# A transformer block with experts: eight later adaLN weight chunks in another order among the w_in chunks

### What is the reference?

```python
mod = silu(c) @ w_ada + b_ada                      # (1, 6 * 1024)
sh1, sc1, gt1, sh2, sc2, gt2 = split(mod, 6)
h = rmsnorm(x, g_pre_mix) * (1 + sc1) + sh1
z = h @ w_in                                       # 5632 columns: q, k, v | u | gates
q, k = rope(q), rope(k)
o = diff_attention(q, k, v, lam)                   # 8 heads
y_a = rmsnorm(o, g_subln) * 0.8 @ w_proj_a
y_b = multiscale_pool(u, w_pool, pool_scale) @ w_proj_b
mixed = (gate_a * y_a + gate_b * y_b) @ w_out
x = x + gt1 * rmsnorm(mixed, g_post_mix)
h = rmsnorm(x, g_pre_ffn) * (1 + sc2) + sh2
f = moe(h)                                         # top 4 of 32 experts
x = x + gt2 * rmsnorm(f, g_post_ffn)
```

### Which lines change?

The list that places the later adaLN chunks goes from one, one, two, two, two behind w_in chunks 2 to 6 to one, one, one, two, three. Of the three behind chunk 6, the first two have their products at once; the third has its product behind the pooling products and the spreading of the first, and ScalarE copies its row behind the pooling copies. VectorE's program is not edited; through `AFTER` it uses one row behind chunk 5's quarters, two behind chunk 6's, and three behind the first three quarters of chunk 7. The list of chunks, and so the order of the loads, follows from `AFTER`.

```diff
-AFTER = {2: [0], 3: [1], 4: [2, 3], 5: [4, 5], 6: [6, 7]}
+AFTER = {2: [0], 3: [1], 4: [2], 5: [3, 4], 6: [5, 6, 7]}
 EARLY = [c for b in range(Z_EARLY) for c in [("in", b)] + [("ada", ADA_LATER[f]) for f in AFTER.get(b, [])]]
...
 # TensorE, at the end of w_in chunk c
-                for f in AFTER.get(c, []):
+                for f in AFTER.get(c, [])[:2]:
                     later(f)
...
 # TensorE, behind the pooling products
-            for f in AFTER[Z_EARLY - 1]:
+            first, *rest = AFTER[Z_EARLY - 1]
+            spread_later(first)
+            later(rest[-1])
+            for f in rest:
                 spread_later(f)
...
 # ScalarE, at the end of w_in chunk b
-                for f in AFTER.get(b, []):
+                for f in AFTER.get(b, [])[:2]:
                     later_row(f)
...
             for j in range(2):
                 act.wait_ge(pool_done, j + 1)
                 copy(dT[:, 2 * j:2 * j + 2, :], bank(4 + j)[:, :]).then_inc(pool_copied, 1)
+            later_row(AFTER[Z_EARLY - 1][-1])
```

### Where does the old version spend its time?

How to read it: one execution, slowest core, us unless ns; L and a number is a source line. 1 busy time by engine, 2 the same in 40 slices (tenths; PEclk the granted TensorE clock), 3 DMA queues, 4 the chain that set the end, 5 groups by cost and what they waited for, 6 DMA issues and landing times.

```text
span 1377.0 us, 20215 instructions
## 1 busy us (share of the span) xinstructions
PE 1236.1 (90%) x7507; PEld 535.6 (39%) x7508; DVE 367.1 (27%) x904; ACT 306.0 (22%) x644; POOL 29.8 (2%) x27
## 2 busy tenths in 40 slices
PE   4898999978999888888899999999888888888996
PEld 1775676634433222322243343433222322232342
DVE  2544577573121111111112112112111111111113
ACT  1434465221211111111121121121111111111111
POOL 0007000000000000000000000000000000000000
PEclk8899999988999999999999999999999999999998
DMA  8989733660799999999989974999999999999794
GB/s 328 370 290 341 283 128 130 225 206 1 286 409 410 410 410 410 410 409 410 410 305 410 410 287 177 411 410 410 410 410 409 410 409 410 410 410 410 289 410 186
DMA packets 138016, 470.40 MB, mean 342 GB/s; under 512 B 9021, under 2 KB 9610, under 8 KB 137866
## 3 DMA queue, kind: packets, MB, share of 16 engines
q1 hardware_dynamic: 137466, 468.41, 87.5%
q10 hardware_dynamic: 528, 1.70, 0.3%
HBM read 469.04 MB, written 1.05 MB: 341 GB/s over the span
## 4 chain that ended last, share of the span: by engine, by line
PE 41%; DMA 32%; SPq 19%; DVE 4%; issue 3%; ACT 1%; DVEq 0%; ACTq 0%
DMA ring<-in_w_exp_dram 28%; PE ps L840 23%; SPq L473 18%; PE pss L603 2%; PE pss L605 2%; PE pss L604 2%; DMA ring<-in_w_ada_dram 2%; PE ps L832 2%; DMA ring<-in_w_in_dram 1%; PE pss L871 1%; PE ps L603 1%; PE pss L770 1%; PE ps L605 1%; PE ps L604 1%; DMA qk<-in_g_post_ffn_dram 1%
## 5 line engine op out<-in xcount | busy, mean ns | idle before, releaser
L840 PE MATMUL ps<-ring,xe 128*64 128x512 f32 x2368 | 546.8, 598 | 53.2 <-DMA ring<-in_w_exp_dram 50.6
L840 PEld LDWEIGHTS ps<-ring,xe 128*64 128x64 f32 x2368 | 156.9, 136 | 383.1 <-issue 228.5
L840 PE MATMUL ps<-ring,aT 128*64 128x512 f32 x1184 | 274.4, 598 | 27.0 <-DMA ring<-in_w_exp_dram 26.5
L1592 DVE TENSOR_SCALAR zg<-ps 128x256 f32<-128x256 f32 x74 | 31.4, 425 | 514.9 <-PE ps L840 514.9
L840 PEld LDWEIGHTS ps<-ring,aT 128*64 128x64 f32 x1184 | 79.7, 136 | 188.4 <-issue 142.7
L1148 ACT ACTIVATE sg<-zg 128x256 f32<-128x256 f32 x74 | 30.9, 417 | 410.0 <-DVE zg L1592 410.0
L1611 DVE SCALAR_TENSOR_TENSOR ye_lo<-ps,wslot,ye_hi 128x512 fp32r<-128x512 f32 x37 | 27.8, 751 | 320.6 <-ACT ye_hi L1169 320.6
L964 ACT ACTIVATE aT<-ps 128x256 f32<-128x256 f32 x74 | 28.4, 383 | 282.8 <-PE ps L862 282.8
L1267 DVE TENSOR_TENSOR p_lo<-ring,p_hi 128x1024 fp32r<-128x1024 f32 x52 | 68.3, 1322 | 56.4 <-ACT p_hi L964 56.2
L603 PE MATMUL pss<-p_hi,hT_hi 128*128 128x512 f32 x144 | 59.5, 413 | 10.5 <-DVE p_lo L1267 10.5
L964 ACT ACTIVATE p_hi<-ring 128x1024 fp32r<-128x1024 f32 x52 | 54.5, 1060 | 59.2 <-PE pss L605 33.8
(11 more groups left out here) (231 smaller groups left out, 896.3 us busy)
## 6 DMA issues: line engine op xcount, KB each, us to landing
ring<-in_w_exp_dram SPq DMA_DIRECT2D x384, 1024.0 KB, 18.2
ring<-in_w_ada_dram SPq DMA_DIRECT2D x12, 2048.0 KB, 10.3
ring<-in_w_in_dram SPq DMA_DIRECT2D x11, 2048.0 KB, 11.1
ring<-in_w_proj_a_dram SPq DMA_DIRECT2D x2, 2048.0 KB, 8.5
ring<-in_w_out_dram SPq DMA_DIRECT2D x2, 2048.0 KB, 8.3
ring<-in_w_proj_b_dram SPq DMA_DIRECT2D x1, 2048.0 KB, 7.4
x<-in_x_dram SPq DMA_DIRECT2D x2, 512.0 KB, 10.1
gt<-in_b_ada_dram SPq DMA_DIRECT2D x2, 512.0 KB, 12.2
```

What stands on the lines that cost most here:

```text
L840: last = nc.tensor.matmul(bank(b)[tile * SLOTS:(tile + 1) * SLOTS, :], lhs, rhs[:, cols + tile * COLS:cols + (tile + 1) * COLS], start=sta ...
```

### How fast was the old version?

| what | value |
|---|---|
| time, median of 3 runs | 1378.27 us (1378.13 to 1378.68) |
| the profiled execution, its own time | 1378.9 us |
| its span | 1377.0 us |
| TensorE matmul busy | 1236.1 us (90%) |
| VectorE, ScalarE busy | 367.1 us (27%), 306.0 us (22%) |
| HBM read and written over the span | 341 GB/s |
| adaLN chunk loads: 12 of 2 MB, median from issue to landing | 10.3 us |
| w_in chunk loads: 11 of 2 MB, median from issue to landing | 11.1 us |
| 110 to 140 us: TensorE busy, granted clock | 26.65 of 30 us, 0.94 |
| 140 to 170 us: TensorE busy, granted clock | 29.69 of 30 us, 1.00 |

### What was predicted before the run?

TensorE, fed by 2 MB chunks through a three-slot ring, was taken to set the pace; a 0.7 us later loop plus 2.0 us for the clock gave +2.7 us: 1381.0 us, 8 times in 10 between 1378.7 and 1383.5.

### What happened to the run time?

The edit cost 0.51% of the run time.

| what | before | after |
|---|---|---|
| time, median of 5 runs of each | 1378.13 us (1376.89 to 1378.68) | 1385.95 us (1381.38 to 1386.93) |
| ratio, after over before | | 1.0051 (95% interval 1.0031 to 1.0070) |
| the same two kernels compared again, 23 and 8 runs | 1377.43 us | 1383.12 us, ratio 1.0039 (1.0026 to 1.0052) |
| the profiled execution, its own time and span | 1378.9 and 1377.0 us | 1381.38 and 1379.5 us |

The change makes the kernel about 0.4 to 0.5% slower. The profiled execution after is the fastest of its five, and so the two traces differ by 2.5 us only.

A forecast was written before the change was run, and what follows sets the result against it.

The forecast's parts named there:

- The give-back behind chunk 6: TensorE behind w_in chunk 6: chunk 7 lands near 148, TensorE idles some 7.5 us, attention loop's first transpose 0.7 us later.
- The clock fell in the hole: TensorE's clock falls after the idle behind the pooling, as before chunk 6, adding about 2 us.
- the gain of the front: At w_in chunks 5 and 6: waits of 1.2 and 3.35 us and some 1.8 us of slow matmuls go.
- slow matmuls: First matmuls of w_in chunk 6, at the lower clock after its wait; some 1.8 us expected to go.
- one adaLN chunk less ahead of w_in chunks 5 and 6: Order of loads: this was to remove both chunks' waits, with chunk 6 ending near 138.1 instead of 147.0.

### Why the time rose by more than twice the forecast

The main cause of the rise is a hole of 7.2 us in TensorE's work, which comes from the place of the eighth adaLN chunk: third behind w_in chunk 6, where only the pooling products (3.7 us) stand between the two products ahead of it and its own. Its product waits for VectorE's use of an earlier row (row 5), this stands behind the splits of w_in chunk 7, and they wait for a load that is issued late. With the eighth chunk left out altogether the changed kernel took 1372.8 instead of 1383.1 us, 10.3 us less, though the chunk's product and spreading take only 2.8 us. That run leaves out a 2 MB load too; but the chain of waits of the changed kernel runs through the hole, and the hole and the slow clock behind it make 7.2 + 1.4 = 8.6 us. What the rest of the change gave, 1.8 us net of the work left out, is smaller than the other 7.5 us.

The forecast was 2.7 us slower; the medians were 5.7 us slower (7.8 us in the comparison with fewer runs).

- **The give-back behind chunk 6 came as forecast in its steps.** The prediction said that w_in chunk 7's load would be issued near 139.9 and land near 148 us, that the splits would end near 152.7, that row 5 would be used by 153.4, and that TensorE would idle some 7.5 us. The trace has 140.63, 148.6 and 153.2 us, a use of row 5 from 153.15 to 153.8 us, and a wait of 7.19 us, ended by that use. That the times of day agree within 1 us is partly luck: this execution was 1.4 us ahead before the change acts, which hides as much of what the front failed to give.
- **The clock fell in the hole, as forecast, and this is small.** The granted clock was 0.5 (1.2 GHz) from about 150 to 157 us, which made the last product 3.24 us long. With 28 unused matmuls in the hole it stayed at 1.00 (2.4 GHz), the product took 1.92 us, and the time was 1383.6 us, no lower than without them. The idea that the clock's fall is the cause was tested so and fell; 1.4 us of it can stand, where the forecast had 2.0.
- **The step that failed is the gain of the front.** The prediction took 6.4 us for it: the waits ahead of w_in chunks 5 (1.2 us) and 6 (3.35 us) gone, and 1.8 us of slow matmuls with them. The first wait went. The second only fell to 1.76 us, and to 2.0 to 2.5 us in six other traces with the same front, so the two waits gave 2.8 us in the changed kernel's trace. TensorE was ready for chunk 6 5.2 us sooner (122.2 instead of 127.4 us; one adaLN product and one spreading less on the way, the first wait gone, and the 1.4 us), while the first split of chunk 6 was done 6.8 us sooner (123.8 instead of 130.6 us); only the difference, 1.6 us, came off the wait.
- **Why chunk 6 was still late.** The prediction counted one adaLN chunk less ahead of w_in chunks 5 and 6. Between these two, however, two adaLN chunks stand in both lists. The load of chunk 6 waits for the last split of chunk 5, whose rounding ScalarE does behind a copy that waits for TensorE's own transposes within chunk 5. Lines of the chain of waits from there, before and then after:

```profile
112.00 0.45 PE ps L566 x4
...
114.12 1.26 DVE p_lo L1267
115.40 11.21 DMA ring<-in_w_in_dram
...
127.79 2.78 DVE p_lo L1267
```

```profile
107.68 0.45 PE ps L566 x4
...
109.80 2.10 DVE p_lo L1271
111.92 9.11 DMA ring<-in_w_in_dram
...
122.20 1.59 DVE p_lo L1271
```

  From the transposes to the first product of chunk 6 it took 130.71 - 112.00 = 18.7 us before and 123.93 - 107.68 = 16.3 us after, while TensorE's own work in between takes 15.4 and 14.5 us. So the wait could fall only by what the load and the splits became shorter; bringing chunk 5 forward brings both ends of this stretch forward. One split became longer, the last of chunk 5, with 2.09 us (109.80 to 111.89) and not the 1.23 us of a split elsewhere; GpSimd ran beside it:

```profile
108.67 2.14 POOL L1650 TENSOR_TENSOR gates<-gates,b1p 32x1024 f32<-32x1024 f32 x1
```

  No run took GpSimd's work away, so its share (0.9 us of the issue, by the difference of the two durations) is read from the trace and not shown by a run; nor did a run move chunk 6's load alone.
- **The slow matmuls came back in some executions.** In the changed kernel's trace the clock held at 1.00 from 120 to 136 us; in the traces with the hole filled and without the eighth chunk, which have the same front, it fell to half after waits of 2.47 and 2.39 us. The forecast counted its 1.8 us as a sure gain.
- **The sum with the mended term.** The forecast was +2.7 us with 6.4 us of gain in front. With 2.8 us measured for the waits, and between 0 and 1.8 us for the clock, it is +4.5 to +6.3 us; the second comparison of before and after measured +5.7 us, and the first +7.8 us.
- **Why the first pair of traces seemed to bear the forecast out.** Their spans differ by 2.5 us, and the first transpose of the attention loop came 2.7 us later (167.70 instead of 165.01 us), just what was forecast. But the granted clock averaged 0.81 over the first 46 us in the kernel before and 0.93 in the changed one, and the changed kernel reached the product behind w_in chunk 4 1.4 us sooner with the same work. From there to the second scores of the attention loop it lost 4.5 us, and 4.9 us in a second trace of it.

That stretch, from the product behind w_in chunk 4 to the second scores, sets all traces side by side without the early clock:

| kernel | the stretch, us | median time, us (ratio to before) |
|---|---|---|
| before | 56.85 | 1377.4 |
| changed, two traces | 61.38, 61.78 | 1383.1 (1.0039) |
| unused matmuls in the hole | 62.26 | 1383.6 (1.0036) |
| row 5 used ahead of the splits | 58.33 | 1382.1 (1.0026) |
| eighth chunk loaded behind w_in chunk 7 | 61.01 | 1381.4 (1.0020) |
| both of these edits | 60.51 | 1381.3 (1.0020) |
| without the eighth chunk | 52.13 | 1372.8 (0.9966) |

The two kernels with the other load order ran on another chip, where the kernel before took 1378.4 us.

Can the hole be mended by order alone? Three runs say only in part. With row 5 used ahead of the splits the waits shrank to 3.3 us in all, and the time was 1382.1 us (ratio to before 1.0026). With the eighth chunk loaded behind w_in chunk 7, row 5 was used 4.3 us earlier, but the product then waited 6.13 us for its own load, which took 12.25 us beside chunk 8's and the gain vectors': ratio 1.0020. With both it was 1.0020 again. So the wait has two candidates close behind one another, the use of row 5 and the chunk's own load, and taking one away hands the hole to the other. All three stay slower than before. By the times the three cannot be ranked; in the traces using row 5 first shortened the stretch most, by 3 us.

Single executions spread more than these gains: 1374.4 to 1381.5 us for the kernel before on one chip, 1380.6 to 1386.0 us for the changed one. Part of it is seen. Behind the routing the clock is at half in every trace, and it came back near 322 to 325 us in the traces with executions of 1378.9 to 1381.8 us, but at 333 to 334 us in the two at 1383.7 and 1384.7 us (the clock from 320 to 330 us was 0.75 to 0.89 in the first and 0.50 in the second). The same work there took 31.3 to 31.7 us in the first and 35.8 to 36.2 us in the second. Why the clock comes back later in some executions stays open, and no trace was had of one at 1386 us.

The Trainium skill, "TensorE: Matmul & The Clock Gate", section "What's actually happening", says that the number of slow matmuls at a kernel's start differs from run to run of one kernel. These traces agree: the granted clock was 0.78 to 0.93 over the same first 46 us. The same section advises against fitting a count of slow matmuls; the difference of two kernels, read from the spans of one trace of each, was off here by 3 us of 5.7.

### What carries over to other kernels?

When a load is moved forward in a ring of slots, follow both ends: when the slot's former content is released, and when the consumer will get there; here both hung on the same earlier chunk, so the consumer came forward with the load, and more than half of the wait stayed. Work put last in a queue of small steps (load, product, copy, spread, use) must be covered by other work at every step; 3.7 us of pooling did not cover a chain that starts with an 8 us load. And before a 0.3% difference between two traces is believed, compare a stretch that the change does not touch, ahead of it and behind it.

### What did the runs show of the hardware?

- A VectorE subtraction of two SBUF tensors, 128x1024, took 1.23 us alone and 1.25 to 3.15 us when it started inside a GpSimd instruction. The one started at 109.80 us, inside a GpSimd instruction that ran until 110.81 us (108.67 + 2.14), ended 1.1 us after that, about its own length; the four of w_in chunk 6 did the same (1.58 to 3.15 us long). By the Trainium skill, "SBUF — State Buffer", section "🔬 SBUF: two separate sides", a VectorE instruction with two SBUF inputs and a GpSimd instruction that reads SBUF exclude each other, and the later waits for the whole of the earlier one; this trace agrees.
- Ahead of w_in chunk 6, waits of 2.39 and 2.47 us were followed by the half-speed clock, and waits of 1.76 to 2.18 us in five other traces of the same front were not.
- Behind the routing the granted clock stayed at half until about 322 to 325 us in five traces of these kernels and until 333 to 334 us in two others, on the same work; the later return cost 4 to 5 us (35.8 and 36.2 us against 31.3 to 31.7 us).
- The load of w_in chunk 7 took 7.93 us in the changed kernel, with another 2 MB load issued 1.7 us behind it (140.63 and 142.35 us). With the load order changed, the adaLN chunk's load had the same neighbour 1.7 us behind it (142.07 and 143.78 us) and also three 0.5 MB loads of gain vectors, issued between 143.9 and 145.1 us on ScalarE's queue, and took 12.25 us. The three loads on the other queue are what differs, so it seems that they lengthened one under way, by 4.3 us; no run moved them alone.
